# Branch weights of a mixer in five 1 MB units, and four buffers for the index scores' relu

## The diff under test

Two edits. `rel4` has four buffers in place of two and lies in a part of the query and key tiles that is written later (slots 8 and 9); the relu of score m waits for VectorE's step m-4, and before the first eviction into that part (unit 9) ScalarE waits for all eight steps. The branch weights are cut into units of 1 MB: one for c (1024 columns), two each for b and a (512 columns); each unit has two halves of 1024 floats per partition, so a half of c serves two branches and a half of b or a serves one. `half_done` then counts a half behind the last branch that it serves, and the places up to which ScalarE and VectorE work ahead are counted in halves.

```
         def unit_block(w, nk, c0):
-            units.append((2 * P, [(nk, 0, 2 * P, w[:, c0:c0 + 2 * P].rearrange("(k p) n -> p k n", p=P))]))
-            cut(len(units) - 1, True, True)
+            wd = UNIT // nk
+            units.append((wd, [(nk, 0, wd, w[:, c0:c0 + wd].rearrange("(k p) n -> p k n", p=P))]))
+            cut(len(units) - 1, True, True, cols_of=wd // 2)
...
+                per = HALF // (nk * 2 * P)
+                us = [unit_block(t[f"w_branch_{name}_2"][0], nk, c0) for c0 in range(0, D, UNIT // nk)]
+                at = [h for u in us for h in (first_half[u], first_half[u] + 1)]
                 for d in range(4):
-                    n["br"].append((unit_block(t[f"w_branch_{name}_2"][0], nk, 2 * d * P), list(zip(ys, l0))))
+                    n["br"].append((at[d // per], d % per * 2 * P, d % per == per - 1, list(zip(ys, l0))))
...
-        rel4 = keep[:, 384:384 + 512].rearrange("p (r w) -> p r w", w=256)
+        rel4 = qk_tiles[:, 2 * CQ:2 * CQ + 4, :]
...
             def index_relu(i):
                 for m in range(2 * (i - 5), 2 * (i - 4)):
                     act.wait_ge(i_s, m + 1)
-                    wait(act, i_a, m - 1)
+                    wait(act, i_a, m - 3)
                     w = P * (m // 4 + 1)
-                    nc.scalar.activation(rel4[:, m % 2, 0:w], bank[2 + m % 2][:, 0:w], ACT.Relu).then_inc(i_r, 1)
+                    nc.scalar.activation(rel4[:, m % 4, 0:w], bank[2 + m % 2][:, 0:w], ACT.Relu).then_inc(i_r, 1)
...
+                if i == 9:
+                    act.wait_ge(i_a, 8)
...
-            for p, (u, _) in enumerate(n["br"]):
-                act_ahead(act, u)
+            for p, (h, _, _, _) in enumerate(n["br"]):
+                hi_to(act, h + 3)
...
-                    lo_dve_to(dve, last(n["br"][j - NJ][0]))
+                    lo_dve_to(dve, n["br"][0][0] + 1 + j - NJ)
...
-            lo_dve_to(dve, last(n["br"][2][0]))
             o_low(dve, NJ + 2)
-            for p, (u, _) in enumerate(n["br"]):
-                dve_ahead(dve, u)
-                group_done(dve, u)
+            for p, (h, _, _, _) in enumerate(n["br"]):
+                lo_dve_to(dve, h + 2)
+                dve.wait_ge(half_done, h + 1)
...
-                for a, h in enumerate(hs(u)):
-                    split_ready(pe, h)
-                    wh, wl = piece(whi, h), piece(wlo, h)
-                    products(b[:, a * S:(a + 1) * S], [((wh[:, k, :], wl[:, k, :]), (y_hi[:, y, :], h_lo[:, l, :]))
-                                                       for k, (y, l) in enumerate(tiles)]).then_inc(half_done, 1)
+                split_ready(pe, h)
+                wh, wl = piece(whi, h), piece(wlo, h)
+                for a in range(2):
+                    cs = slice(c + a * P, c + (a + 1) * P)
+                    mm = products(b[:, a * S:(a + 1) * S], [((wh[:, k, cs], wl[:, k, cs]), (y_hi[:, y, :], h_lo[:, l, :]))
+                                                            for k, (y, l) in enumerate(tiles)])
+                if ends:
+                    mm.then_inc(half_done, 1)
```

More of the change, by code:

```diff
@@ L297, in program, with cut @@
         ALL = "all"
-        def cut(u, by_columns, dve, plain=False, rows_of=None):
+        def cut(u, by_columns, dve, plain=False, rows_of=None, cols_of=P):
             first_half.append(len(halves))
@@ L304, in cut @@
             if by_columns:
-                pieces = [(src[:, :, c:min(c + P, w)], nk, min(P, w - c)) for c in range(0, w, P)]
+                pieces = [(src[:, :, c:min(c + cols_of, w)], nk, min(cols_of, w - c)) for c in range(0, w, cols_of)]
             else:
@@ L1982, in mixers_dve @@
                 if h == 0:
-                    nc.vector.tensor_scalar(at, rel4[:, m % 2, 0:w], vflat[:, tb, V_IW:V_IW + 1], None, ALU.mult).then_inc(i_a, 1)
+                    nc.vector.tensor_scalar(at, rel4[:, m % 4, 0:w], vflat[:, tb, V_IW:V_IW + 1], None, ALU.mult).then_inc(i_a, 1)
                 else:
-                    nc.vector.scalar_tensor_tensor(at, rel4[:, m % 2, 0:w], vflat[:, tb, V_IW + h:V_IW + h + 1], at,
+                    nc.vector.scalar_tensor_tensor(at, rel4[:, m % 4, 0:w], vflat[:, tb, V_IW + h:V_IW + h + 1], at,
                                                    ALU.mult, ALU.add).then_inc(i_a, 1)
@@ L2157, in branch @@
             def branch(p):
-                u, tiles = n["br"][p]
+                h, c, ends, tiles = n["br"][p]
                 b = br_bank(p)
```

## The computation

```
a_q, a_k, a_v, i_q, i_k, i_w, b_..., c_..., mix_g = split(rms(x) @ w_in)
rel   = relu(einsum("bqhd,bsd->bqhs", i_q, i_k))        # index scores, 4 heads
score = einsum("bqhs,bqh->bqs", rel, i_w); idx = top_k(score, 64)
y_a = sparse_attention_a(...) @ w_branch_a              # 512 x 1024
y_b = sparse_attention_b(...) @ w_branch_b              # 512 x 1024
y_c = dilated_attention(...)  @ w_branch_c              # 256 x 1024
g = sigmoid(mix_g)                                      # three gates, each 256 x 1024
x = x + (g0 * y_a + g1 * y_b + g2 * y_c) @ w_out
```

## Where the time went without the edit

| | us |
|---|---|
| median of three runs | 1592.48 (1591.21 to 1593.01) |
| profiled execution, its own time | 1592.46 |
| its span, first to last instruction | 1590.7 |
| TensorE busy | 1557.9 |
| VectorE busy | 1010.4 |
| ScalarE busy | 826.0 |
| GpSimd busy | 496.6 |

### Profiler output for the unedited kernel

How to read it: one execution, slowest core, us unless ns; L and a number is a source line. 1 busy time by engine, 2 the same in 40 slices (tenths; PEclk the granted TensorE clock), 3 DMA queues, 4 the chain that set the end, 5 groups by cost and what they waited for, 6 DMA issues and landing times.

```text
span 1590.7 us, 27425 instructions
## 1 busy us (share of the span) xinstructions
PE 1557.9 (98%) x10556; PEld 1421.5 (89%) x10556; DVE 1010.4 (64%) x2103; ACT 826.0 (52%) x1527; POOL 496.6 (31%) x470
## 2 busy tenths in 40 slices
PE   7999999999999999999999999999999999999998
PEld 6888899887889999999888889988887778999998
DVE  5899867355666686665389998645145555675522
ACT  4676656445455544444257666444236555554432
POOL 1787634332233200000057775154221112000043
PEclk9999999999999999999999999998999999999999
DMA  6554455465644568865345445554642213666653
GB/s 190 148 158 136 133 173 176 158 157 132 114 127 133 159 186 207 204 186 186 107 139 153 134 133 164 164 159 136 172 143 65 69 41 104 202 185 186 170 164 118
DMA packets 327333, 237.43 MB, mean 149 GB/s; under 512 B 18049, under 2 KB 314371, under 8 KB 327204
## 3 DMA queue, kind: packets, MB, share of 16 engines
q1 hardware_dynamic: 315736, 228.70, 49.8%
q10 hardware_dynamic: 11468, 6.98, 2.1%
HBM read 233.93 MB, written 1.74 MB: 148 GB/s over the span
## 4 chain that ended last, share of the span: by engine, by line
PE 83%; DVE 10%; ACT 4%; issue 1%; DMA 1%; POOL 1%; DVEq 0%; SPq 0%; ACTq 0%; POOLq 0%
PE bank L734 17%; PE bank L736 7%; PE bank L737 7%; PE bank L738 7%; PE bank L785 3%; PE bank L787 3%; PE bank L786 3%; PE bank L1487 3%; PE bank L1488 3%; PE bank L1489 3%; PE bank L1166 2%; DVE bank L1041 2%; PE bank L748 2%; DVE wlo L378 2%; PE bank L1263 2%; ACT scratch L1202 1%
## 5 line engine op out<-in xcount | busy, mean ns | idle before, releaser
L369 ACT CAST whi<-ring 128x1024 fp32r<-128x1024 f32 (+3 forms) x352 | 341.3, 985 | 246.1 <-PE bank L738 85.9
L378 POOL TENSOR_TENSOR wlo<-ring,whi 128x1024 fp32r<-128x1024 f32 (+3 forms) x112 | 249.0, 2227 | 681.9 <-ACT whi L369 681.9
L378 DVE TENSOR_TENSOR wlo<-ring,whi 128x1024 fp32r<-128x1024 f32 (+4 forms) x240 | 309.8, 1299 | 229.4 <-ACT whi L369 227.8
L734 PE MATMUL bank<-sqb,ring 128*128 128x256 f32 x1536 | 339.0, 381 | 4.9 <-DVE sqb L632 4.9
L734 PEld LDWEIGHTS bank<-sqb,ring 128*128 128x128 f32 x1536 | 292.6, 191 | 46.7 <-issue 5.5
L984 POOL TENSOR_TENSOR scratch<-scratch 128x256 f32<-128x256 f32 x288 | 200.2, 732 | 360.3 <-ACT scratch L930 350.8
L736 PE MATMUL bank<-xh,whi 128*128 128x256 f32 x928 | 265.6, 286 | 0.3 <-DVE xl L654 0.3
L737 PE MATMUL bank<-xl,whi 128*128 128x256 f32 x928 | 264.2, 285 | 0.0
L738 PE MATMUL bank<-xh,wlo 128*128 128x256 f32 x928 | 264.0, 285 | 0.0
L1041 DVE SCALAR_TENSOR_TENSOR bank<-scratch,convw,bank 128x256 f32<-128x256 f32 x576 | 231.1, 481 | 0.0
L736 PEld LDWEIGHTS bank<-xh,whi 128*128 128x128 f32 x928 | 179.7, 194 | 5.7 <-issue 5.2
(11 more groups left out here) (301 smaller groups left out, 2865.7 us busy)
## 6 DMA issues: line engine op xcount, KB each, us to landing
ring<-in_a_w_in_dram SPq DMA_DIRECT2D x64, 512.0 KB, 5.2
ring<-in_b_w_in_dram SPq DMA_DIRECT2D x32, 1024.0 KB, 5.9
ring<-in_c_w_in_dram SPq DMA_DIRECT2D x64, 512.0 KB, 5.5
ring<-in_w_in_dram SPq DMA_DIRECT2D x26, 1024.0 KB, 5.3
ring<-in_w_ffn_in_dram SPq DMA_DIRECT2D x44, 512.0 KB, 5.1
ring<-in_a_w_in_dram SPq DMA_DIRECT2D x16, 1024.0 KB, 5.1
ring<-in_a_w_out_dram SPq DMA_DIRECT2D x16, 1024.0 KB, 5.5
ring<-in_w_ffn_out_dram SPq DMA_DIRECT2D x16, 704.0 KB, 4.6
```

What stands on the lines that cost most here:

```text
L369: nc.scalar.copy(piece(whi, h)[:, :, 0:n], src).then_inc(hi_done, 1)
L378: engine.tensor_tensor(piece(wlo, h)[:, :, 0:n], src, piece(whi, h)[:, :, 0:n].bitcast(F32), ALU.subtract).then_inc(done, 1)
L734: mm = nc.tensor.matmul(o, halves[h][1][:, k, :], sqb[:, k, :], start=(k == 0), stop=(k == KD - 1))
```

## Expected

TensorE, busy in 98% of the span, was taken as the bound, leaving its idle and low-clock time to win: 1592.5 - 4.8 (part 1) - 3.5 (part 2) = 1584.2 us; range 1580.5 to 1589, likeliest case 1583 to 1586 (chance 0.45).

## Timing with the edit

Run time went down by 0.52%.

The changed kernel takes 1584.97 us (median of five runs, 1583.32 to 1586.32), the kernel before 1592.8 beside it; the ratio is 0.9948 with a 95% interval of 0.9933 to 0.9962. That is 7.8 us less; 1584.2 was forecast.

A forecast was written before the change was run, and what follows sets the result against it.

The forecast's parts named there:

- Part 1, the gap: Index scores: with four slots relus 2 and 3 run before TensorE asks, so its wait goes: 3.2 us less.
- Part 1, the low clock behind the gap: TensorE's 3.4 us at 0.50 after the relu gap goes with it: 1.6 us less; the compression matmuls' low clock stays.
- Rival (b): The low clock stays, moved elsewhere, costing 1.6 us or 3.1 us: 1585.8 to 1587.3 us; chance 0.17.
- Part 2: Larger branch weight units: 6.1 us of gaps, waits and low clock gone, 2.7 us new; 3.5 us less by layout.
- loop: Attention (job) loop: GpSimd's low halves hold VectorE's L1192 twice, making TensorE 0.7 us later together.
- wait before branch 5: Branch stage: half 3's low part stands behind o_low, two multiplies and GpSimd's half 4; TensorE waits 1.0 us.
- output unit: VectorE comes late to the second half of the output unit, as before; TensorE waits 1.0 us.
- The add of two SBUF operands: VectorE's L2069 was assumed to wait for GpSimd, unseen in the trace; without that, part 2 gains 4.3 us.
- (a): GpSimd's operations fall beside VectorE's, so no hold bites; part 2 gives 5.2 us: 1582.5 or 1581.5 us; chance 0.18.
- (c): One gain is swallowed as TensorE arrives early at something paced by loads or VectorE: 1588 to 1589; chance 0.14 with (e).
- (e): Part 1 does not take effect, another condition still holding relu 2: 1589 us; chance 0.14 with (c).
- (d): Branch stage becomes paced by VectorE held behind GpSimd, TensorE waits and its clock falls: about 1600 us; chance 0.06.

The follow-up runs named there:

- e3: The changed kernel with the low parts of all ten branch halves on VectorE, none on GpSimd: 1583.69 us, ratio 0.9950.
- e4: The changed kernel with branch half 3's low part moved ahead of the last o_low on VectorE: 1584.04 us, ratio 0.9951.
- r5: The kernel before with the four relu slots alone, branch weights as before, executed once more: 1587.69 us (one run).
- e5: The changed kernel with twelve branch units, each cut as one half (12 halves instead of 10): 1589.47 us, ratio 0.9979.
- e2: The changed kernel with the two old relu slots, so the larger branch units alone: 1589.06 us, ratio 0.9980.
- r4: The changed kernel, unchanged, executed and profiled a third time: 1585.66 us (one run).
- e6: The changed kernel with three relu slots instead of four: 1585.64 us, ratio 0.9953.
- e8: The changed kernel with low parts of branch halves 0 to 3 on VectorE and half 3's ahead of the last o_low: 1583.94 us, ratio 0.9945.

## Looking back

### Why the prediction was right, and where not

The time (1585.0 for 1584.2) is inside the likeliest case's own range; the sum behind it was about 1 us too large, in one term.

- **Part 1, the gap, 3.2 us.** Right: 3.20 by starts, 3.15 for the stage at equal clock, 3.4 as timed alone. Relus 2 and 3 released at once, nothing late behind them.
- **Part 1, the low clock behind the gap, 1.6 us.** This is the term that was mis-sized. The stretch close behind the gap goes, in ten of ten executions. But I had taken the later low clock, in the compression matmuls, as a fixed amount from one execution. There one to three stretches stand whichever slots the kernel has: 3, 1, 1 and 1 in the four executions with the gap, 2.1 on average in the ten without it. The stage as a whole holds 2.5 with the gap and 2.1 without: at 1.53 us each that is 0.6 us, not 1.6, and with this scatter it can't be told from nothing. The granted clock of the timed runs agrees: on average 0.9939 in 41 of before and 0.9941 in 12 of part 1 alone, a fifth of a stretch (one is 0.0011 of the span). Rival (b) with one stretch, 1585.8, is nearest to what the mechanism came to, and 1585.0, 1586.0 and 1585.7 lie around it. The single pair of profiles would have hidden this: it shows 6.25 us in this stage, 3.15 of gap and 3.1 of two executions' luck. And it shows S 3.3 us later, of which one low stretch in the first 40 us is a part; together they nearly cancel, so the total looks as forecast.
- Three executions of the kernel before had four, two and two stretches in this stage. The Trainium skill (TensorE: Matmul & The Clock Gate, Part 1) says that the gate runs free of the kernel and that the count of slow matmuls differs between runs; that they differ, these executions bear out, and what sets the count none of them shows. I had weighed that sentence and given it no part of the sum; it should have made the 1.6 a range.
- **Part 2, 3.5 us.** Right: 4.11 - 0.93 = 3.2 by stages (3.4 and 3.8 against the other two executions of before), 3.2 as timed alone. By terms: loop 0.7 forecast, 0.93 measured (0.46 for each hold, half of which stands as a wait); wait before branch 5 1.0 forecast, 1.08 measured, by the order and the hold that I had named (e3 takes the hold away, e4 the order: each removes it); output unit 1.0 forecast, 0.6 measured; low clock behind the 2 us wait, 1.5 gone, as in every execution with a shorter wait or none. Half 5 was ready in time, no branch after 5 waits.
- **The add of two SBUF operands.** The row that was missing is there now: L2074 takes 2.41 and 2.71 us beside GpSimd and 0.69 alone, while the multiplies with an operand in a bank take their 0.69 also inside a GpSimd operation, as in the earlier trace rows. The Trainium skill (SBUF — State Buffer, Who interferes with whom) says that a VectorE instruction with two SBUF inputs contends with a GpSimd one that reads SBUF; for the add the trace agrees.
- **Rivals.** (a) is out: both holds bit. (c) and (e) are out as causes here: in after no wait of TensorE stands behind a load, and relu 2 is released. In r5 and e5 a late load did reach TensorE, by way of relus 0 and 1, for 0.5 and 0.8 us. (d) is out: e3 gives VectorE more to do and gains. Its mechanism exists, in e5, from a low part that falls behind the last o_low and not from holds in every pair.
- **The working.** The terms of part 2 give 6.1 - 2.7 = 3.4, its layout 3.5. The range starts at 1580.5 "from (a)'s low end", but (a) goes down to 1581.5 only; nothing stands behind the last 1 us.
- I read the gain of the larger units as fewer small gaps, casts and loads. e5 shows another part of it, which I didn't name: the loop prepares a number of halves, so larger halves carry more of TensorE's work over the gates.

What stays open: what part of the 3.3 us ahead of S is the clock and what the loads of the start; and what sets the count of low stretches in the compression matmuls. Fourteen executions do not tell it. Nor do the parts add up in the clock: its average over the timed runs is 0.9955 in 11 of after, one and a half stretches fewer than before, but 0.9941 and 0.9940 with one part alone, a fifth of a stretch or less, though the profile of e2 shows the branch stretch gone.

### What to carry to other kernels

Profile both kernels more than once before giving a price to a low clock: compare stages between anchors at equal low time, price a wait by the starts on both sides of it, and let parts timed alone check the sum. Where a helper prepares a fixed number of pieces ahead, a larger piece is a longer lead; look at which piece is the first outside it, and what it stands behind in its queue. An engine that stands behind another's operations may be helped by more work: moving GpSimd's halves to VectorE made VectorE earlier.

### What the runs showed of the hardware

- In 14 executions the first stage had one to four stretches at 0.50 (3.4 us each in the rows), one and the same kernel two to four. In the compression matmuls each cost 1.53 us, whatever the kernel; in the attention loop 1.17 (r4). Near 790 us one stood in every execution; before 40 us in twelve of fourteen.
- In the branch stage TensorE's clock fell behind each wait of 2.0 us (five of five) and not behind the 1.08 us one (none of five); behind the relu gap (waits of 0.8 and 1.7 us) in four of four. That isn't a threshold: in the loop TensorE waits 1.17 us at the same place in every execution, and in four (r4, e3, e5, e6) a low stretch starts 2.7 to 2.8 us after that wait ends; in the others none does.
- A VectorE low half that starts with GpSimd's waits it out whole and then works, in e8:
```profile
1344.18 2.49 POOL L379 TENSOR_TENSOR wlo<-ring,whi 128x1024 fp32r<-128x1024 f32 x1 [2.07 <-ACT whi L370]
...
1344.33 3.42 DVE L379 TENSOR_TENSOR wlo<-ring,whi 128x1024 fp32r<-128x1024 f32 x1
```
3.42 us are 2.3 of standing and 1.1 of work. It cost no time there: TensorE waits for no half of the branches in e8.
